# One bias step per attention job instead of one per query tile

## The diff under test

For each job, DVE takes both maxima and then makes one bias for both tiles, with one count of `bias_ready`, where it made a bias and a count after each maximum. ACT waits once per job for it and then runs all eight exponentials; the tail of the job before that (`mix_lower`) stays between the two maxima. For swa jobs the sink's maximum, its gap and the exponential of the gap are taken once over eight columns instead of twice over four.

```diff
             def job_exps(n, kind, scale):
+                act.wait_ge(bias_ready, c.next(bias_ready))
+                if kind == "swa":
+                    nc.scalar.activation(stat[:, 4, n % 2, :], stat[:, 4, n % 2, :], ACT.Exp)
                 for t in range(T):
-                    act.wait_ge(bias_ready, c.next(bias_ready))
-                    if kind == "swa":
-                        v = stat[:, 4, n % 2, HPG * t:HPG * t + HPG]
-                        nc.scalar.activation(v, v, ACT.Exp)
                     for j in range(HPG):
...
+                    dve.wait_ge(scores, 2 * m + 1)
+                    nc.vector.tensor_reduce(stat[:, 0, par, 0:4], ps[:, sb, :].rearrange("p (h k) -> p h k", k=P), AX.X, ALU.max)
+                    if n >= 3:
+                        mix_lower(jobs, n - 3)
+                    dve.wait_ge(scores, 2 * m + 2)
+                    wide = ps[:, sb + 1:sb + 3, :].rearrange("p b (h k) -> p (b h) k", k=S)
+                    link(nc.vector.tensor_reduce(stat[:, 0, par, 4:8], wide, AX.X, ALU.max))
+                    if kind == "swa":
+                        sk = sinks[:, 4 * i:4 * i + 4].unsqueeze(1).to_broadcast([P, T, 4])
+                        v = stat[:, 0, par, :].rearrange("p (t h) -> p t h", t=T)
+                        link(nc.vector.tensor_tensor(v, v, sk, ALU.max))
+                        nc.vector.tensor_tensor(stat[:, 4, par, :].rearrange("p (t h) -> p t h", t=T), sk, v, ALU.subtract)
                     scale = {"nsa": DH ** -0.5, "swa": 1.0, "mla": QK ** -0.5}[kind]
-                    for t in range(T):
-                        dve.wait_ge(scores, 2 * m + 1 + t)
-                        src = (ps[:, sb, :].rearrange("p (h k) -> p h k", k=P) if t == 0 else
-                               ps[:, sb + 1:sb + 3, :].rearrange("p b (h k) -> p (b h) k", k=S))
-                        top = stat[:, 0, par, HPG * t:HPG * t + HPG]
-                        link(nc.vector.tensor_reduce(top, src, AX.X, ALU.max))
-                        if kind == "swa":
-                            sk = sinks[:, HPG * i:HPG * i + HPG]
-                            link(nc.vector.tensor_tensor(top, top, sk, ALU.max))
-                            nc.vector.tensor_tensor(stat[:, 4, par, HPG * t:HPG * t + HPG], sk, top, ALU.subtract)
-                        nc.vector.tensor_scalar(stat[:, 1, par, HPG * t:HPG * t + HPG], top, -scale, None,
-                                                ALU.mult).then_inc(bias_ready, 1)
-                        if t == 0 and n >= 3:
-                            mix_lower(jobs, n - 3)
+                    nc.vector.tensor_scalar(stat[:, 1, par, :], stat[:, 0, par, :], -scale, None,
+                                            ALU.mult).then_inc(bias_ready, 1)
```

## What the kernel has to compute

```python
# first block, selected and window branches
p_s = masked_softmax(s_s, valid_s)
p_w = masked_softmax(jnp.einsum('bqghd,bkgd->bghqk', qb, kwb), valid_w)
# second block, swa with sinks
m = jnp.maximum(jnp.max(s, axis=-1, keepdims=True), sink)
p = jnp.exp(s - m)
p = p / (jnp.sum(p, axis=-1, keepdims=True) + jnp.exp(sink - m))
# second block, mla
p = jax.nn.softmax(s, axis=-1)
```

## Where the time went without the edit

| | |
|---|---|
| median of 3 runs | 2285.11 us (2284.12 to 2285.22) |
| profiled execution: its time, its span | 2285.11 us, 2283.4 us |
| mean granted TensorE clock | 0.988 |
| busy: PE, DVE, ACT | 97%, 66%, 44% of the span |
| chain that ended last: PE, issue, DVE, ACT | 60%, 36%, 2%, 1% |
| nsa jobs, exponentials | 273.5 us to about 342 us |
| swa and mla jobs, maxima to the last exponentials | 1406.0 us to about 1457 us |

### Profiler output for the unedited kernel

How to read it: one execution, slowest core, us unless ns; L and a number is a source line. 1 busy time by engine, 2 the same in 40 slices (tenths; PEclk the granted TensorE clock), 3 DMA queues, 4 the chain that set the end, 5 groups by cost and what they waited for, 6 DMA issues and landing times.

```text
span 2283.4 us, 29520 instructions
## 1 busy us (share of the span) xinstructions
PE 2212.5 (97%) x11498; PEld 1893.8 (83%) x11498; DVE 1511.5 (66%) x1450; ACT 1011.6 (44%) x1261; POOL 15.1 (1%) x40
## 2 busy tenths in 40 slices
PE   7999999999999999999999898999999999999997
PEld 6888888788888888888878697887888888888886
DVE  6676466777777668767788865557555555655655
ACT  5443273544344344344355544535444444443442
POOL 1000000000000000000000000000000000000000
PEclk9999999999999999999999998999999999999999
DMA  8775407687877877878867353355656656556553
GB/s 323 288 277 177 145 23 281 237 279 279 300 258 288 296 269 256 315 258 287 294 238 283 120 193 111 111 192 155 187 193 179 199 194 195 184 186 202 181 196 122
DMA packets 213107, 499.68 MB, mean 219 GB/s; under 512 B 10068, under 2 KB 12680, under 8 KB 199800
## 3 DMA queue, kind: packets, MB, share of 16 engines
q1 hardware_dynamic: 211528, 491.16, 63.3%
q0 software_dynamic: 1456, 6.72, 0.8%
HBM read 495.68 MB, written 2.17 MB: 218 GB/s over the span
## 4 chain that ended last, share of the span: by engine, by line
PE 60%; issue 36%; DVE 2%; ACT 1%; DMA 1%; SPq 0%; POOL 0%; DVEq 0%; ACTq 0%; POOLq 0%
PE ps L1520 17%; PE ps L1509 9%; PE ps L1511 9%; PE ps L1510 9%; PE ps L1525 9%; PE ps L1692 2%; PE ps L1748 1%; PE ps L1567 1%; PE ps L1620 1%; PE ps L1698 0%; PE ps L1584 0%; PE ps L1634 0%; ACT prob L699 0%; PE ps L1749 0%; PE ps L1746 0%
## 5 line engine op out<-in xcount | busy, mean ns | idle before, releaser
L904 DVE TENSOR_TENSOR lower<-raw,upper 128x1024 fp32r<-128x1024 f32 (+2 forms) x733 | 883.7, 1215 | 522.9 <-ACT upper L496 519.7
L496 ACT ACTIVATE upper<-raw 128x1024 fp32r<-128x1024 f32 (+2 forms) x733 | 769.4, 1055 | 950.3 <-PE ps L1511 530.6
L1520 PE MATMUL ps<-xs,upper 128*128 128x512 f32 x2688 | 675.9, 393 | 5.1 <-DVE h L994 4.3
L1520 PEld LDWEIGHTS ps<-xs,upper 128*128 128x128 f32 x2688 | 484.1, 189 | 93.7 <-issue 6.2
L1509 PE MATMUL ps<-upper,hidden 128*128 128x512 f32 x1024 | 399.2, 390 | 0.0
L1510 PE MATMUL ps<-lower,hidden 128*128 128x512 f32 x1024 | 398.5, 389 | 0.0
L1511 PE MATMUL ps<-upper,hidden 128*128 128x512 f32 x1024 | 398.4, 389 | 0.0
L1525 PEld LDWEIGHTS ps<-xs,lower 128*128 128x128 f32 x2688 | 366.7, 190 | 26.3
L1525 PE MATMUL ps<-xs,lower 128*128 128x256 f32 x2688 | 374.8, 282 | 0.0
L1509 PEld LDWEIGHTS ps<-upper,hidden 128*128 128x128 f32 x1024 | 192.3, 188 | 40.3 <-DVE lower L904 0.9
L1511 PEld LDWEIGHTS ps<-upper,hidden 128*128 128x128 f32 x1024 | 192.2, 188 | 40.0
(11 more groups left out here) (257 smaller groups left out, 1185.8 us busy)
## 6 DMA issues: line engine op xcount, KB each, us to landing
raw<-in_ffn_w_dram SPq DMA_DIRECT2D x128, 1024.0 KB, 6.0
raw<-in_w_ff_dram SPq DMA_DIRECT2D x128, 1024.0 KB, 5.3
modraw<-in_w_mod_dram SPq DMA_DIRECT2D x96, 1024.0 KB, 7.8
raw<-in_nsa_w_in_dram SPq DMA_DIRECT2D x40, 1024.0 KB, 5.2
raw<-in_nsa_w_out_dram SPq DMA_DIRECT2D x16, 1024.0 KB, 7.1
raw<-in_ple_w_gate_dram SPq DMA_DIRECT2D x16, 1024.0 KB, 5.1
raw<-in_w_out_dram SPq DMA_DIRECT2D x16, 1024.0 KB, 5.1
raw<-in_w_in_dram SPq DMA_DIRECT2D x12, 1024.0 KB, 5.2
```

Source lines behind the costliest of these rows:

```text
L496: nc.scalar.activation(dst, src, ACT.Copy).then_inc(upper_ready, 1)
L904: nc.vector.tensor_tensor(low, src, up, ALU.subtract).then_inc(lower_ready, 1)
L1520: mm(ps[:, 4 * par + f, :], up[:, kk, f * P:(f + 1) * P], both, start=(k == 0), stop=False, skip_group_check=True)
```

## A guess before measuring

PE was taken to bound the kernel, attention stretches included. Losses of 4 us (nsa) and 4.3 us (swa) made about 8.5 us, plus perhaps half a microsecond of clock: 2294 us, range 2289 to 2300, chance of slower 0.80.

## Timing with the edit

Run time went up by 0.57%.

The changed kernel takes 2296.69 us (median of 5 runs, 2295.38 to 2297.61) where the kernel before takes 2284.12 us (5 runs, 2282.74 to 2285.22): 12.6 us more, a ratio of 1.0057 with a 95% interval of 1.0047 to 1.0068. The whole interval lies above 1, so it is slower, and the time is inside the predicted range of 2289 to 2300 us. The profiled execution has a span of 2294.1 us (2283.4 us before).

What follows compares the result with a forecast made beforehand.

Steps and rivals of the forecast that it cites:

- Saved small steps buy nothing: Attention stretches: about half the bias, sink and gap steps, each about 0.17 us, go, off PE's path, gaining nothing by itself.
- Tile 0's exponentials move behind the second bias: Each job: tile 1's exponentials, division and transposes come about 1.5 us later; tile 0's bank comes free about 3 us later.
- The nsa jobs lose about 4 us: Nsa jobs: compressed branch holds the first two; the other six lose 0.7 us each, 4 us, as PE has other work.
- The swa and mla jobs lose about 4.3 us: Swa part: second job's tile 0 1.6 us late, next job 1.7, then mixes cover it; product about 1 us; 4.3 us.
- half a microsecond of clock: Granted clock: longer PE pauses may cost about another half microsecond.
- The other side: PE's other work covers the delay, 4 us of saved steps release transposes earlier: about 2282 us; chances 0.03 faster, 0.17 same.

## Afterwards

### Why the prediction was right in direction and range, with one term too small

The main cause, shown by a run: tile 0's exponentials start only when tile 1's maximum is done, and TensorE then waits for what follows them. With ScalarE's wait for both biases put into the kernel before, and nothing else, it took 2298.13 us against 2284.64, a ratio of 1.0057 (1.0041 to 1.0072); the change itself has 1.0057 (1.0047 to 1.0068). TensorE's waits for exponentials ahead of its scores rose from 4.5 us in all to 9.1 us with the change, and to 9.0 us in that run.

- *Saved small steps buy nothing, since PE bounds the attention stretches.* Right. DVE's busy time fell by 2.4 us and ACT's by 1.2 us, and the run that kept all the small steps and only joined the wait came to the same ratio.
- *Tile 0's exponentials move behind the second bias: the division comes 1.5 us later in each job, and tile 0's bank is free 3 us later.* Right in kind, somewhat less in size: in the fourth nsa job the eight exponentials end 1.1 us later and those of tile 0 2.1 us later, in a trace in which PE was 0.3 us ahead at that point.
- *The nsa jobs lose about 4 us, 0.7 us in each of six jobs.* Right in the sum, not in its steps. With one bias in the nsa jobs only, the kernel took 2288.86 us, 4.2 us more (interval 2.3 to 6.4), and PE's work in the traces of before and after shifts by 3.8 us over these jobs. The trace shows it in lumps: transposes 0.45 us late in two jobs, mixes 0.93 and 0.58 us late in the same two because `mix_lower` waited for a copy of ACT (0.26 us of idle DVE in the first) that now stands behind later exponentials, and 1.25 us at the product behind the jobs, whose first step waits for all exponentials. A last 0.16 us at the mix behind it makes up the sum. The mixes and the product there were not in the prediction, and most jobs lost nothing, so that the two numbers agree is in part luck.
- *The swa and mla jobs lose about 4.3 us, with half a microsecond of clock.* Right in mechanism, too small: with one bias in these jobs only, the kernel took 2290.84 us, 6.2 us more (interval 4.6 to 10.1). In the traces, from the transposes that open this part to the mix that closes it, 71.87 us with one bias stand against 64.31 us with two, 7.6 us more, both entered at about the same granted clock (0.84 and 0.78 over the first 3 us). Term by term in those two traces: the first job 3.0 us where 1.6 was forecast, the second 1.4 (1.7 forecast), the next three 1.8 together (none forecast, as the mixes were to cover it), the product 1.4 (1.0 forecast).
- *The step that was mis-sized* is thus the term for the swa and mla jobs. Of the first job's 3.0 us, 1.3 were a fall of the granted clock: in the changed kernel PE waited 3.53 us, and its next scores ran at a granted clock of 0.75 over 5 us; with 32 transposes that nobody reads put into that wait the clock stayed at 1.00 there and PE was 1.33 us sooner. The rest, 1.6 us, is the forecast number. And the steady jobs, taken as covered, made PE wait 0.72, 0.63 and 0.25 us.
- *The other side, a time of about 2282 us because other PE work covers the delay.* It covers part of it in the nsa jobs only: 3.8 us lost in eight jobs, though in the one looked at the exponentials end 1.1 us later.

The forecast added up to about 9 us; measured are 12.6 (interval 10.7 to 15.5). The 3.8 us of the nsa jobs and the 7.6 us of the late ones make 11.4 us, and what is over lies inside the interval. The two traces of before and after alone would have told 3.5 us for the late jobs, since in the trace before PE came to them at half clock (eight transposes in 1.94 us, 1.06 in the run with one bias in the nsa jobs only) and the clock fell once more behind a wait of 2.06 us. Between the nsa and the late jobs, where nothing was changed, those two traces differ by another 3.2 us; but the trace with one bias in the late jobs only, unchanged up to there, loses 3.0 us against the same trace of the kernel before. So this part is not shown to come from the change.

### What to carry to other kernels

One bias in place of two is no gain when the first of the two was what let the next engine start early: count when each consumer may start, not how many instructions run. Where jobs follow one another through the same buffer, the wait for both halves also keeps the half that could be free by then from being refilled, and a stage without other work for the bounding engine (here the first two swa jobs) pays for it in full. Compare the granted clock at the entry of a stretch before reading a difference of some microseconds from two traces.

### What the runs showed of the hardware

TensorE's granted clock in the late jobs differs from execution to execution of the same code: the eight rope transposes that open them took 1.94 us in the kernel before, at 0.50, and 1.06 us in that kernel with a few transposes added far ahead of them; the stretch that begins with them took 68.34 and 64.36 us. The clock fell behind some waits of a few microseconds and not behind others. In the changed kernel it was 0.75 over 5 us behind a wait of 3.53 us and 1.00 behind one of 2.22 us; with the first wait filled, it was behind the second, of the same 2.22 us, that it fell, to 0.72. In the kernel before it was 0.66 over 5 us behind a wait of 2.06 us, and with the added transposes 1.00 behind the same wait. The Trainium skill, "TensorE: Matmul & The Clock Gate" (Part 1: The HAM clock gate), says that the gate passes either half or all of the clock and that its effect differs between runs of one kernel. The rows agree with both: in the changed kernel the pairs of score matmuls for tile 0 follow one another every 0.43 us behind the first wait and every 0.22 us behind the second, and values such as 0.75 come only as means over a stretch.
